# Routed experts of a hybrid decoder layer on one core: gate and up with 256 moving columns, down projection one block later, vacant slots not gathered

### What is the reference?

```python
# 1032 tokens, TOP_K = 6 of 64 experts each; slots padded to blocks of 128, one expert per block
slot_tok = full((cap,), n).at[dest].set(tok_sorted).reshape(n_blocks, 128)   # vacant slot: token n = 1032
slot_w   = zeros((cap,)).at[dest].set(w_sorted).reshape(n_blocks, 128)       # vacant slot: weight 0
def expert_block(i, acc):
    tok, e = slot_tok[i], block_e[i]
    y = (silu(h_pad[tok] @ w_gate[e]) * (h_pad[tok] @ w_up[e])) @ w_down[e]
    return acc.at[tok].add(y * slot_w[i][:, None])
```

### What was edited?

In `gate_up` the operands change places: the transposed rows `e_xT` are now stationary and 256 columns of a weight matrix move, 16 matmuls (32 instructions) in place of 32 (64). The hidden rows then lie with slots on partitions, in a new tile `e_h`, and are transposed by two TensorE transposes (`turn_hidden`) and a copy on ScalarE. The down projection of block n comes after gate_up(n+1) and turn(n+2). The load of `e_down` for block n+1 is issued after the loads of gate and up for block n+2. The gather has a bound: row numbers beyond the last token (those of vacant slots) are not fetched, and both `e_x` buffers are set to zero once at the start. The diff, cut to its core (allocations and semaphore names left out):

```diff
-            def load(n, i, u):
-
-                e = sp.value_load(k.plan[0:1, bass.ds(n, 1)], min_val=0, max_val=NE - 1)
-                rows = bass.ds(e * P, P)
+            def load_gate_up(n, u):
+                rows = expert_rows(n)
                 sp.wait_ge(gu_done, n + 1)
                 sp.dma_start(wg[u]...).then_inc(gu_loaded[u], 16)
                 sp.dma_start(wu[u]...).then_inc(gu_loaded[u], 16)
+
+            def load_down(n, u):
+                rows = expert_rows(n)
                 sp.wait_ge(down_done, n + 1)
                 sp.dma_start(wd[u]...).then_inc(down_loaded[u], 16)
 
-            load(0, 0, 0)
-            load(1, 0, 1)
+            load_gate_up(0, 0)
+            load_down(0, 0)
+            load_gate_up(1, 1)
...
                     with sp.If(nb > n + 2):
-                        load(n + 2, i + 1, u)
+                        load_gate_up(n + 2, u)
+                    with sp.If(nb > n + 1):
+                        load_down(n + 1, 1 - u)
...
-                g.indirect_dma_start(xg[u][:], None, d["x1"], bass.IndirectOffsetOnAxis(rows, 0)).then_inc(gathered[u], 16)
+                g.indirect_dma_start(xg[u][:], None, d["x1"], bass.IndirectOffsetOnAxis(rows, 0), bounds_check=NTOK - 1,
+                                     oob_is_err=False).then_inc(gathered[u], 16)
...
+            for u in range(2):
+                g.memset(xg[u][:], 0.0)
+            g.drain()
             gather(k.toks[:, 0:1], 0)
...
-                for w, at in ((wg, 0), (wu, 2 * P)):
-                    for f in range(2):
-                        for c in range(DC):
-                            mm = nc.tensor.matmul(pG[u][:, at + f * P:at + (f + 1) * P], w[u][:, c, f:FE:2], xT[u][:, c],
-                                                  start=(c == 0), stop=(c == DC - 1))
+                for w, at in ((wg, 0), (wu, FE)):
+                    for c in range(DC):
+                        mm = nc.tensor.matmul(pG[u][:, at:at + FE], xT[u][:, c], w[u][:, c], start=(c == 0), stop=(c == DC - 1))
                 mm.then_inc(gu_done, 1)
 
+            def turn_hidden(n, u):
+                pe.wait_ge(h_ready, n + 1)
+                for f in range(2):
+                    mm = nc.tensor.transpose(pG[u][:, f * P:(f + 1) * P], hid[u][:, f:FE:2], k.ident[:])
+                mm.then_inc(h_turned, 1)
+
             def down(n, i, u):
-                pe.wait_ge(h_ready, n + 1)
+                pe.wait_ge(hT_ready, n + 1)
...
             turn(0, 0, 0)
             gate_up(0, 0, 0)
+            turn(1, 0, 1)
+            turn_hidden(0, 0)
...
                     with pe.If(nb > n):
                         with pe.If(nb > n + 1):
-                            turn(n + 1, nxt, 1 - u)
+                            gate_up(n + 1, nxt, 1 - u)
+                        with pe.If(nb > n + 2):
+                            turn(n + 2, i + 1, u)
                         down(n, i, u)
                         with pe.If(nb > n + 1):
-                            gate_up(n + 1, nxt, 1 - u)
+                            turn_hidden(n + 1, 1 - u)
...
+            def hidden_turned(n, u):
+                act.wait_ge(h_turned, n + 1)
+                nc.scalar.copy(hT[u][:], pG[u][:, 0:FE].rearrange("p (f r) -> p f r", r=P)).then_inc(hT_ready, 1)
...
                     with act.If(nb > n):
                         with act.If(nb > n + 1):
-                            x_half(act, nc.scalar.copy, xT_act, 0, n + 1, 1 - u)
+                            silu(n + 1, 1 - u)
+                        with act.If(nb > n + 2):
+                            x_half(act, nc.scalar.copy, xT_act, 0, n + 2, u)
+                        with act.If(nb > n + 1):
+                            hidden_turned(n + 1, 1 - u)
                         y_ready(act, n)
                         nc.scalar.activation(ysb[u][:, 0], pY[u][:, 0], ACT.Copy, scale=...).then_inc(y_act, 1)
-                        with act.If(nb > n + 1):
-                            silu(n + 1, 1 - u)
...
                         with v.If(nb > n + 1):
-                            x_half(v, nc.vector.tensor_copy, xT_dve, 1, n + 1, 1 - u)
                             nc.vector.tensor_copy(gather_rows[1 - u][:], k.toks[:, bass.ds(n + 3, 1)]).then_inc(gather_staged, 1)
+                            hidden(n + 1, 1 - u)
+                        with v.If(nb > n + 2):
+                            x_half(v, nc.vector.tensor_copy, xT_dve, 1, n + 2, u)
                         y_ready(v, n)
...
-                        with v.If(nb > n + 1):
-                            hidden(n + 1, 1 - u)
```

More of the change, by code:

```diff
@@ L2079, in experts @@
         gather_rows, add_rows = two(sb, "gather_rows", [P, 1], I32), two(sb, "add_rows", [P, 1], I32)
-        sg, hT, ysb = two(sb, "e_silu", [P, 2 * P]), two(sb, "e_hT", [P, 2 * P]), two(sb, "e_y", [P, 2, 512])
+        sg, hid, hT = two(sb, "e_silu", [P, FE]), two(sb, "e_h", [P, FE]), two(sb, "e_hT", [P, 2, P])
+        ysb = two(sb, "e_y", [P, 2, 512])
         pT = ps("e_pT", [P, 2, 512])
@@ L2089, in experts @@
             sem(n) for n in ("x_turned", "xT_act", "xT_dve", "e_gu_done", "e_silu_ready", "e_h_ready", "e_down_done", "y_act", "y_dve"))
+        h_turned, hT_ready = sem("e_h_turned"), sem("e_hT_ready")
         block = ctx.enter_context(nc.Block())
@@ L2100, in _, with expert_rows @@
             nb = number_of_blocks(sp)
-            def load(n, i, u):
-                e = sp.value_load(k.plan[0:1, bass.ds(n, 1)], min_val=0, max_val=NE - 1)
-                rows = bass.ds(e * P, P)
+            def expert_rows(n):
+                return bass.ds(sp.value_load(k.plan[0:1, bass.ds(n, 1)], min_val=0, max_val=NE - 1) * P, P)
+            def load_gate_up(n, u):
+                rows = expert_rows(n)
                 sp.wait_ge(gu_done, n + 1)
@@ L2192, in down @@
                     for f in range(2):
-                        mm = nc.tensor.matmul(pY[u][:, h], hT[u][:, f * P:(f + 1) * P], wd[u][:, f, h * 512:(h + 1) * 512],
+                        mm = nc.tensor.matmul(pY[u][:, h], hT[u][:, f], wd[u][:, f, h * 512:(h + 1) * 512],
                                               start=(f == 0), stop=(f == 1))
@@ L2224, in silu @@
                 act.wait_ge(gu_done, n + 3)
-                nc.scalar.activation(sg[u][:], pG[u][:, 0:2 * P], ACT.Silu).then_inc(silu_ready, 1)
+                nc.scalar.activation(sg[u][:], pG[u][:, 0:FE], ACT.Silu).then_inc(silu_ready, 1)
+            def hidden_turned(n, u):
+                act.wait_ge(h_turned, n + 1)
+                nc.scalar.copy(hT[u][:], pG[u][:, 0:FE].rearrange("p (f r) -> p f r", r=P)).then_inc(hT_ready, 1)
             x_half(act, nc.scalar.copy, xT_act, 0, 0, 0)
             silu(0, 0)
+            x_half(act, nc.scalar.copy, xT_act, 0, 1, 1)
+            hidden_turned(0, 0)
             with act.Fori(0, NBLK // 2) as i:
@@ L2246, in hidden @@
                 v.wait_ge(silu_ready, n + 1)
-                nc.vector.tensor_tensor(hT[u][:], sg[u][:], pG[u][:, 2 * P:4 * P], ALU.mult).then_inc(h_ready, 1)
+                nc.vector.tensor_tensor(hid[u][:], sg[u][:], pG[u][:, FE:2 * FE], ALU.mult).then_inc(h_ready, 1)
             x_half(v, nc.vector.tensor_copy, xT_dve, 1, 0, 0)
             hidden(0, 0)
+            x_half(v, nc.vector.tensor_copy, xT_dve, 1, 1, 1)
             with v.Fori(0, NBLK // 2) as i:
```

### What does the profiler show before the change?

The page is one execution under the profiler, slowest core; times in us unless marked ns, Lnnn a source line. Parts: engine busy times, 40 slices in busy tenths (PEclk is TensorE's granted clock), DMA queues, the critical chain, the costliest instruction groups (busy, mean ns, idle before and its releaser), DMA issues. The chain is left out here.

```text
span 2912.8 us, 42097 instructions
## 1 busy us (share of the span) xinstructions
PE 2259.9 (78%) x13369; PEld 1731.1 (59%) x13369; DVE 974.5 (33%) x2216; ACT 407.9 (14%) x814; POOL 518.3 (18%) x751
## 2 busy tenths in 40 slices
PE   7999975629998678987034799914999999999980
PEld 4766644509998456765023344303888888888860
DVE  3334316640000444443677356540111111111113
ACT  1111110000000244443000001000111111111111
POOL 0000001011320243221122000053222222221213
PEclk9999967657998699998566899956999999999995
DMA  6011030137885000001231321005999999999973
GB/s 225 29 47 41 26 103 25 37 72 247 283 283 170 12 8 4 7 4 73 112 123 62 126 79 66 31 3 210 343 341 343 343 342 342 343 342 342 341 231 131
DMA packets 167994, 457.98 MB, mean 157 GB/s; under 512 B 30588, under 2 KB 101156, under 8 KB 141336
## 3 DMA queue, kind: packets, MB, share of 16 engines
q1 hardware_dynamic: 108176, 327.50, 31.0%
q0 software_dynamic: 27744, 103.88, 12.7%
q10 hardware_dynamic: 32000, 25.70, 2.8%
HBM read 391.84 MB, written 69.95 MB: 159 GB/s over the span
## 5 line engine op out<-in xcount | busy, mean ns | idle before, releaser
L2184 PEld LDWEIGHTS e_pG<-e_xT,e_gate 128*128 128x128 f32 x2144 | 264.5, 197 | 32.4 <-issue 31.2
L888 PE MATMUL ph<-pages,weight_room 128*128 128x128 f32 (+1 forms) x2176 | 260.0, 284 | 22.2 <-DMA pages<-o_kv_cmp_prompt 22.2
L888 PEld LDWEIGHTS ph<-pages,weight_room 128*128 128x128 f32 x2176 | 258.3, 201 | 23.4 <-issue 22.9
L2184 PE MATMUL e_pG<-e_xT,e_gate 128*128 128x128 f32 x2144 | 264.5, 282 | 0.8 <-ACT e_xT L2212 0.8
L2184 PE MATMUL e_pG<-e_xT,e_up 128*128 128x128 f32 x2144 | 263.5, 281 | 0.0
L2184 PEld LDWEIGHTS e_pG<-e_xT,e_up 128*128 128x128 f32 x2144 | 257.8, 196 | 0.0
L2193 PE MATMUL e_pY<-e_down,e_hT 128*128 128x512 f32 x536 | 247.6, 605 | 9.0 <-DVE e_hT L2247 1.0
L2247 DVE TENSOR_TENSOR e_hT<-e_silu,e_pG 128x256 f32<-128x256 f32 x67 | 28.3, 422 | 470.5 <-ACT e_silu L2225 470.5
L2193 PEld LDWEIGHTS e_pY<-e_down,e_hT 128*128 128x128 f32 x536 | 96.3, 189 | 117.6 <-issue 117.6
L2138 POOL DMA_INDIRECT s_acc<-e_y,add_rows x67 | 106.2, 1585 | 215.8 <-DVE e_y L2260 215.8
L1166 PE MATMUL att_pO<-v_rows,probsT 128*128 128x128 f32 x1056 | 143.8, 282 | 0.0
(11 more groups left out here) (452 smaller groups left out, 2898.9 us busy)
## 6 DMA issues: line engine op xcount, KB each, us to landing
e_gate<-i_exp_gate SPq DMA_DIRECT2D x67, 1024.0 KB, 5.6
e_up<-i_exp_up SPq DMA_DIRECT2D x67, 1024.0 KB, 8.2
e_down<-i_exp_down SPq DMA_DIRECT2D x67, 1024.0 KB, 8.1
pages<-i_cache_kv_cmp ACTq DMA_DIRECT2D x192, 128.0 KB, 6.4
pages<-i_cache_kv_cmp SPq DMA_DIRECT2D x192, 128.0 KB, 5.8
pages<-i_cache_kv_cmp POOLq DMA_DIRECT2D x128, 128.0 KB, 5.4
w_in_sb<-i_w_in SPq DMA_DIRECT2D x3, 2048.0 KB, 14.2
weight_room<-i_x SPq DMA_DIRECT2D x8, 512.0 KB
```

The lines of the kernel that those rows point to most:

```text
L888: mm = nc.tensor.matmul(ph[h][:, kv * P:kv * P + n], w1[:, kv, c], moving(c, kv), start=(c == 0), stop=(c == EC - 1))
L2184: mm = nc.tensor.matmul(pG[u][:, at + f * P:at + (f + 1) * P], w[u][:, c, f:FE:2], xT[u][:, c], start=(c == 0), stop=(c == DC - 1))
```

### How long did it take before?

| what | value |
|---|---|
| median of 3 runs | 2916.04 us (2911.89 to 2917.42) |
| the profiled execution, its own time | 2914.63 us |
| its span, first to last instruction | 2912.8 us |
| mean granted TensorE clock, whole span | 0.873 |
| loads of `e_gate`, `e_up`, `e_down` | 67 each, 1024 KB each |
| first gather of `experts` issued | 1996.47 us into the span |
| first instruction of `finish` | 2858.73 us |

### What was predicted before the run?

TensorE paces blocks at 12.24 us; after the change DMA was to bind at 11.7. 66 periods x 0.54 = 35.6 us less, minus 4.2 for start and end, gives 31.4 saved: about 2885 us, range 2866 to 2912.

### What happened to the run time?

Run time went down by 1.6%.

| | before | after |
|---|---|---|
| median, same chip | 2914.47 us (4 runs, 2911.89 to 2917.42) | 2866.34 us (4 runs, 2866.09 to 2867.59) |
| ratio, 95% interval | | 0.9837 (0.9823 to 0.9852) |
| span of the profiled execution | 2912.8 us | 2864.4 us |
| first load of the experts to first load of `finish` | 862.1 us | 816.1 us |
| one block, mean over the steady part | 12.233 us | 11.447 us |

The change saves 48 us; 31 were forecast. The measured 2866.34 us lies inside the stated range, 2866 to 2912, by 0.3 us, at the end that belongs to rival A (2870), not near the forecast's 2885. The stage of the experts explains 46.0 us of the profile's 48.4; the other 2.3 lie ahead of it, in stages whose code is the same in both kernels (the experts' first load was issued between 1994 and 2003 us over the profiles of this study). I take them as variation, not as an effect.

The account below looks back on a forecast made before the run.

Parts of the forecast that it names:

- rival A: Experts' blocks: TensorE stays the bound at 11.48 us a block, total 2870 us; chance 0.32.
- What bounds the kernel now: Experts' blocks before the change: TensorE paces them at 12.24 us, with 0.39 us hidden in the SiLU, product, down chain.
- TensorE after the change: Per block: gate and up 6.94, transposes 0.89, down 3.43, hidden transposes 0.22, together 11.48 us, 0.76 less.
- the signs named ahead: Profile after: 0.217 us pitch, no gap before down, 11.7 us period, `e_gate` or `e_up` waits, share 1.0, fewer bytes.
- I take 11.7 us: Block period after the change, chosen between bounds of 11.48 (TensorE) and 11.89 us (DMA); DMA-bound forecast, chance 0.38.
- clean DMA work: A block's transfers at clean rates: 11.3 us before the change, 10.95 after, with 0.35 less gather.
- the meeting of adds and loads: DMA in each block: slow work where adds meet loads, 0.9 us before the change, between 0 and 0.9 after.
- this counter-argument: Loads' queue, empty today during an add, would no longer be once TensorE outruns it, so part of 0.9 us goes.
- The gather's 0.35 us: Gather in each block: vacant rows not fetched, 28% of the gather, save 0.35 us of DMA time.
- Rival C: Experts' blocks: DMA bound without relief from vacant rows, period 11.9 to 12.24 us, total 2909 us; chance 0.18.
- Start and end: Edges of the experts' stage: memsets before the first gather +1.9 us, last adds +2.3 us, together +4.2 (1 to 6).
- Rival D: Experts' blocks: adds stretch amid a full queue of loads, period 12.5 us, total 2938 us, slower; chance 0.08.

Follow-up runs that it names:

- defer_128: Changed kernel with gate and up back at 128 columns and no hidden transposes, later down projection kept: 2897.55 us, ratio 0.9932, a block in 11.853 us.
- six_gather_all: Changed kernel with 2 of 8 channel chunks of gate and up left out and vacant rows fetched again: 2846.15 us, ratio 0.9755, a block in 11.166 us.
- gather_all: Changed kernel with the bound taken from the gather, so vacant rows are fetched again: 2870.69 us, ratio 0.9839, a block in 11.457 us.
- The second pair: Changed kernel less 2 of 8 gate and up chunks, vacant rows skipped (2851.11 us, block 11.206) or fetched (2846.15 us, block 11.166).
- wide_in_place: Changed kernel with 256 columns moving, but the down projection and its load in their old place: 2942.3 us, ratio 1.0086, a block in 12.574 us.

### Why was the prediction right in sign, and where its size was wrong?

The forecast said that the DMA engines become the bound, and they did not: TensorE paced every block. That the time is inside the range is no merit of the mechanism, as the range was drawn to take in rival A's.

**What bounds the kernel now: right.** TensorE paced the blocks before, and a wait of 0.39 us that no view calls a wait lay between transposes and down. `defer_128` got 0.380 us a block for it.

**TensorE after the change: right, 11.48 against 11.447.** Matmuls of 256 columns came 0.216 us apart ((3.62 - 0.38)/15; 0.217 was taken from the earlier trace rows). Gate and up take 6.91 us (6.94), transposes 0.87 (0.89), down 3.44 (3.43), hidden transposes 0.23 (0.22). The branches cost nothing that shows. Of the signs named ahead, the pitch of 0.217 us, the closed gap before down, the share of 1.0, 9.76 MB fewer and adds 6 to 9 us apart came true; the two that belong to the forecast's mechanism, a period of 11.7 and waits for `e_gate` or `e_up`, did not. The fear that copies or hand-overs would open a gap held only for the kernel in the old order.

**"I take 11.7 us": this step failed, and with it the forecast.** To the 10.95 us of clean DMA work it added 0.75 us for the meeting of adds and loads, out of the 0.9 us seen before, which put DMA above TensorE's 11.48. It rested on two readings. One was that DMA share near 1.0 in every window means that no time is left. The runs show the same share of 1.01 to 1.03 from 331 to 376 GB/s; it doesn't tell how much more could be moved. The other was that most of the 0.9 us over the clean sum of 11.3 is a cost that stays, as adds and loads slow each other down. In `six_gather_all` loads stand in the queue without a break, and a block with all its rows goes in 11.17 us: the clean sum, or a little less. Where the 0.9 us lay, the lines of the loads' queue tell, 2300 to 2500 us (packets, MB, share of the 16 engines), of the kernel before, `gather_all` and `six_gather_all`:

```profile
q1 hardware_dynamic: 7085, 51.64, 68.6%
q1 hardware_dynamic: 7568, 55.07, 66.7%
q1 hardware_dynamic: 7743, 56.37, 67.7%
```

For the 3.15 MB of a block that is 8.4 us of all 16 engines before (0.686 x 200 x 3.15 / 51.64), and 7.6 us in the other two, where the clean rate gives 7.4. The queue of gathers and adds hardly changed (4.1, 4.1 and 3.9 us, clean 3.9). So it was the load packets that took longer in the kernel before, and in the two faster kernels most of that extra time was gone, in `six_gather_all` with an add under way nearly all the time. Even the slowest microseconds of a block of `six_gather_all`, 2306 to 2310, move 299 to 315 GB/s, where the earlier trace rows had 172 and 225:

```profile
2308.00:2309.00 1.00, 1.00 (x6) 0.70 (x5) 0.23 (x2) 0.11 (x1) 0.00 (x0) 1.00 1.02 299
```

Why the load packets took longer in the kernel before no run shows. The prediction named this counter-argument, that part of the 0.9 goes once a queue stands, and gave it too little weight; nearly all of it went. (Its aside that a block's loads are all in while an add runs was loose: `e_down`, issued at 2315.87 us and landing after 7.9, was in at about 2323.8, 6 us after the add's issue.) With a cost of meeting of zero its own sum would have put DMA at 11.3 us with all rows, 10.95 without, both below TensorE's 11.48: rival A. The adds had "2 to 3 us to spare" in the changed kernel, as forecast (8.1 + 1.0 against 11.45).

**The gather's 0.35 us: no such term.** DMA did not bind, so bytes saved bought 0.01 us (11.457 against 11.447), and even at the DMA limit they bought nothing (11.206 against 11.166). Rival C's reason, that skipped rows free only the less busy engines, was never put to the test by this kernel. The Trainium skill, "DMA: Bandwidth & Descriptors", section "The descriptor swizzle", states the rule that it rests on, engines 0 to 7 for partitions 0 to 63 and the rest for the others. The second pair agrees with it, but no row here shows one DMA engine by itself, so it isn't shown.

**Start and end: +4.2 forecast, +5.9 measured.** 66 blocks at 0.786 would be 51.9 us, and the stage gained 46.0. Start: +2.3 (1.9 forecast), since the memsets hold the first gather and the transposes wait for it. End: from the end of the last up (2770.67) to the last add 12.6 us (12.3 forecast), so +2.6 by the same working. The remaining 1.0 us went in the first blocks, before the steady pace; the prediction had no term for it.

**The sum.** 66 x 0.786 - 5.9 = 46.0 us in place of 31.4. Of the difference of 14.6, 66 x 0.25 = +16.3 is the period, and -1.7 the edges. Rival A named the mechanism and the time within 4 us; the prediction gave it 0.32, and 0.38 to the forecast. That A's 50.2 - 4.2 = 46.0 us is the stage's gain to the tenth is luck: 1.7 us more from the period and 1.7 more at the edges cancel. Rival D's mechanism, adds that stretch amid loads, showed only in kernels with less TensorE work, and there at 11.2 us, not at 12.5.

### What carries over to other kernels?

A DMA share near 1.0 does not say that DMA is full; ask which engine waits for which transfer, and if none does, cut the bounding engine's work in a throwaway kernel to find the next limit. A wait can hide between two groups of one engine: hold their start-to-start distance against count times pitch. An edit that loses alone may pay beside another (the wide form +0.34 us alone, the later down -0.38, both -0.79), and an idle tail behind the last useful instruction is worth reading: skipping 16 empty loop pairs gave a third as much as the whole change.

### What did the runs show of the hardware that was not expected?

- An indirect gather with a bound keeps a packet for each row out of bounds; 2384 rows turned into 2384 more packets under 512 B, and the share of the software queue fell from 12.7 to 12.4%, each of its own span (370 to 355 us of all 16 engines).
- DMA share stood between 1.01 and 1.03 while the rate ranged from 331 to 376 GB/s (with the same bytes a block, 343 to 376); `wide_in_place`, at 12.57 us a block and 322 GB/s, had 0.96.
- An add of 128 rows of 4 KB took 6.1 us from issue to landing alone, 8.1 in the changed kernel and 10.1 when the loads' queue never ran empty.
- The same 3.15 MB of loads kept the 16 DMA engines busy for 8.4 us a block in the kernel before and for 7.6 us in `gather_all` and `six_gather_all` (cause open).
- At the DMA limit, gathering fewer rows did not make a block shorter, and the blocks were less even (cause open).
- A pair of blocks that are not in use costs GpSimd 1.03 us of loop and branches.
